# Reordering the output matmuls of the linear-attention groups: by row half outside, by chunk inside

**Profiler page.** One profiled execution on the slowest core, in us unless ns is written; L12 is line 12 of the kernel. 1 busy time (PEld: TensorE's weight loads), 2 busy tenths in 40 slices (PEclk: granted clock), 3 DMA queues, 4 the chain that ended last, 5 costly groups with the idle time before them and its releaser, 6 DMA issues.

```text
span 2781.0 us, 35088 instructions
## 1 busy us (share of the span) xinstructions
PE 2698.0 (97%) x14088; PEld 2202.9 (79%) x14088; DVE 1482.7 (53%) x2349; ACT 627.9 (23%) x1152; POOL 541.7 (19%) x468
## 2 busy tenths in 40 slices
PE   8999999999999999999999989999999999999998
PEld 3888888888888867877777777777778888888887
DVE  6645444344443474167655688867444444444444
ACT  4200000000000044243345688851110000000002
POOL 0065456465420000005420032220000000000001
PEclk9999999999999999999999999999999999999999
DMA  8112112222211122111233100025201111111112
GB/s 294 38 65 65 61 57 73 87 87 91 91 47 37 40 85 66 50 57 62 84 116 107 63 1 1 16 84 161 82 24 53 45 45 53 45 46 52 45 45 76
DMA packets 198289, 187.67 MB, mean 67 GB/s; under 512 B 7645, under 2 KB 149770, under 8 KB 198026
## 3 DMA queue, kind: packets, MB, share of 16 engines
q1 hardware_dynamic: 190160, 171.83, 19.4%
q10 hardware_dynamic: 7994, 13.97, 1.3%
HBM read 161.39 MB, written 24.38 MB: 67 GB/s over the span
## 4 chain that ended last, share of the span: by engine, by line
PE 86%; DVE 6%; ACT 4%; issue 2%; DMA 1%; ACTq 0%; POOL 0%; DVEq 0%; SPq 0%
PE psum L221 26%; PE psum L222 25%; PE psum L223 25%; DVE ptl L1995 2%; PE psum L1876 1%; ACT pth L1945 1%; PE psum L314 1%; ACT prob L1928 1%; PE psum L1500 1%; PE psum L1894 1%; PE psum L1893 1%; PE psum L408 1%; DVE wl L198 1%; PE psum L570 0%; DMA raw<-in_w_out_dram 0%
## 5 line engine op out<-in xcount | busy, mean ns | idle before, releaser
L221 PE MATMUL psum<-nh,wh 128*128 128x512 f32 (+2 forms) x1688 | 627.7, 372 | 1.4 <-DVE wl L198 1.4
L222 PE MATMUL psum<-nl,wh 128*128 128x512 f32 (+2 forms) x1688 | 613.8, 364 | 0.0
L223 PE MATMUL psum<-nh,wl 128*128 128x512 f32 (+2 forms) x1688 | 613.3, 363 | 0.0
L814 ACT ACTIVATE silu_a<-psum 128x512 f32<-128x512 f32 (+1 forms) x110 | 61.2, 556 | 1494.2 <-PE psum L223 1494.2
L196 DVE CAST wh<-raw 128x1024 fp32r<-128x1024 f32 (+1 forms) x173 | 122.4, 708 | 492.9 <-PE psum L223 492.8
L221 PEld LDWEIGHTS psum<-nh,wh 128*128 128x128 f32 (+1 forms) x1688 | 317.3, 188 | 65.9 <-issue 7.1
L222 PEld LDWEIGHTS psum<-nl,wh 128*128 128x128 f32 (+1 forms) x1688 | 317.2, 188 | 52.7 <-issue 4.1
L223 PEld LDWEIGHTS psum<-nh,wl 128*128 128x128 f32 (+1 forms) x1688 | 316.8, 188 | 52.3
L846 DVE SCALAR_TENSOR_TENSOR h<-psum,gates,h 128x512 f32<-128x512 f32 (+1 forms) x400 | 270.9, 695 | 155.9 <-PE psum L223 153.7
L221 PE MATMUL psum<-hidh,wh 128*128 128x512 f32 (+1 forms) x880 | 331.3, 376 | 11.1 <-DVE hidl L830 7.6
L222 PE MATMUL psum<-hidl,wh 128*128 128x512 f32 (+1 forms) x880 | 326.7, 371 | 0.0
(11 more groups left out here) (258 smaller groups left out, 3769.1 us busy)
## 6 DMA issues: line engine op xcount, KB each, us to landing
raw<-in_w_ffn_up_dram SPq DMA_DIRECT2D x88, 512.0 KB, 3.9
mod_part<-in_w_mod_dram SPq DMA_DIRECT2D x96, 256.0 KB, 4.2
raw<-in_w_ffn_down_dram SPq DMA_DIRECT2D x44, 512.0 KB, 3.7
raw<-in_w_in_dram SPq DMA_DIRECT2D x34, 512.0 KB, 3.9
mod_raw<-in_w_mod_dram SPq DMA_DIRECT2D x12, 1024.0 KB, 13.9
gates_saved<-staged ACTq DMA_DIRECT2D x40, 256.0 KB, 2.0
merge_gate<-gates_saved SPq DMA_DIRECT2D x8, 1024.0 KB, 5.2
x_rows<-in_x_dram SPq DMA_DIRECT2D x8, 512.0 KB, 8.1
```

What stands on the lines that cost most here:

```text
L221: pe.matmul(o, hi_w, hi_x, start=first, stop=False)
L222: pe.matmul(o, hi_w, lo_x, start=False, stop=False)
L223: return pe.matmul(o, lo_w, hi_x, start=False, stop=last)
L814: nc.scalar.activation(silu_a[:, c, 0:w], ps[c][:, 0:w], ACT.Silu).then_inc(self.a_free, 1)
```

**Timings so far.**

- median of 3 runs: 2778.81 us (2777.26 to 2782.8)
- the profiled execution's own time, and its span: 2782.8 us, 2781.0 us
- TensorE busy (PE): 2698.0 us, 97% of the span
- TensorE weight load (PEld): 2202.9 us, 79%
- VectorE, ScalarE, GpSimd busy: 53%, 23%, 19%
- chain that ended last: PE 86%, DVE 6%, ACT 4%
- granted TensorE clock, mean: 0.994

**Task.**

```
o_inter = einsum('bhcd,bhde->bhce', q * exp(b), s)      # state of the chunks before, per direction
o_intra = einsum('bhij,bhje->bhie', A, v)               # within the chunk
o       = o_inter + o_intra                             # forward + flipped backward
```

**Patch.** The loops around the output matmuls of a group are exchanged. Before, each chunk has the two heads' score matmuls, then for each direction the two heads' state matmuls, head after head. Now one head goes through all four chunks, each with its score matmul and its two state matmuls, and then the other head does. The matmuls, their operands, the accumulation of each output block and the semaphores are the same.

```diff
-            for cc in range(4):
-                ch, here = 4 * hf + cc, slice(cc * P, (cc + 1) * P)
-                for par in range(2):
-                    pe.matmul(ps[OUT_PAIR[par]][:, here], vtok(ch, 2 * t + par), scores[:, par, cc, :],
-                              start=True, stop=False)
-                for d in range(2):
-                    for par in range(2):
-                        r = slice(DK * par, DK * par + DK)
-                        mm = pe.matmul(ps[OUT_PAIR[par]][:, here], states[r, d, ch, t, :], qdec[r, d, here],
-                                       start=False, stop=(d == 1))
+            for par in range(2):
+                r = slice(DK * par, DK * par + DK)
+                for cc in range(4):
+                    ch = 4 * hf + cc
+                    o = ps[OUT_PAIR[par]][:, cc * P:(cc + 1) * P]
+                    pe.matmul(o, vtok(ch, 2 * t + par), scores[:, par, cc, :], start=True, stop=False)
+                    for d in range(2):
+                        mm = pe.matmul(o, states[r, d, ch, t, :], qdec[r, d, cc * P:(cc + 1) * P],
+                                       start=False, stop=(d == 1))
             mm.then_inc(g_oz, 1)
```

**Effect.** The kernel now needs 0.51% more time.

The changed kernel takes 2794.94 us (2788.24 to 2797.19), against 2778.81 (2776.15 to 2783.41) before, each the median of seven executions; the ratio is 1.0051, with a 95% interval of 1.0041 to 1.0061. On 2778.81 us that is 14.2 us more, 11.4 to 17.0. The two medians lie 16.1 us apart, but all nineteen executions of the changed kernel on record have a median of 2793.59, 14.8 us above, so the ratio's 14.2 is used here. The change makes the kernel slower by half a per cent.

The account below looks back on a forecast made before the run. The prediction took TensorE to bound the stretch: 3.34 us more per group, half from turns and half from lost pairs, 13.4 over four groups, less 1.4 swallowed by waits, 12.0 on 2778.8, giving 2790.8 us, range 2784 to 2795.

Parts of the forecast that it names:

- TensorE bounds the stretch: Between 1285 and 1445 us TensorE's only notable waits are 5.9 us for VectorE's ek tile; added instructions move the end.
- A turn costs 0.20 us: In a group's output matmuls, each switch between full-array and half-array records costs 0.20 us; eight extra turns, half of 3.34.
- Half records on one half take the full 0.11 us each: In the changed blocks, four same-half records have no neighbour to run beside: 0.44 us instead of 0.22.
- the prediction's rival: Same-half matmuls overlap too and turns cost nothing in short blocks: time stays at 2778.8 us; chance of same 0.09.
- A half record runs abreast only beside a neighbour on the other half: In a group's half-array work, two neighbours on opposite halves run abreast, 0.056 us each against 0.11.
- Waits swallow 1.4 us of the work: Of TensorE's 5.9 us of waits, 1.4 absorb added work, as VectorE's chain hangs partly on TensorE's results.
- the full sum of 13.4: Added TensorE work over four groups, 3.34 us each, before waits swallow any.
- the 12.0 that was forecast: Added time in us left of 13.4 over four groups after waits swallow 1.4.

**Why the prediction was right, and which step of it missed.**

The main cause of the slowdown: in the new order two full-array records and four half-array records of one head alternate, eight times in a group. So TensorE turns fifteen times instead of seven between the two shapes, at 0.20 us each. And the half-array records lose the partner on the other row half beside which they ran, so that each takes 0.11 us instead of 0.056, because the other head's records stand further on than TensorE reaches. A block of two full and four half records takes 1.06 us, and the stretch across a group grows from 6.16 to 9.47 us. Four groups make 13.2 us; the times give 14.2 us (11.4 to 17.0), a ratio of 1.0051.

**TensorE bounds the stretch: right.** The prediction held that what is added to TensorE's instruction stream moves the end. TensorE waited 5.9 us for VectorE's products before and 5.9 us after, and the 13.2 us that the trace adds on TensorE lie inside the interval of the times.

**A turn costs 0.20 us: right.** Four full records took 0.44 us behind full-array work and 0.64 behind half-array work before. With the turns doubled but the halves still alternating, a stage of four half records took 0.42 us, two pairs of 0.11 and a turn of 0.20, and the kernel took 2789.09 us against 2780.68, ratio 1.0028. The Trainium skill, "TensorEngine Tiling (Array Packing)", Key Properties, says that changing the tiling mode drains the engine; the 0.20 us at each turn agrees.

**Half records on one half take the full 0.11 us each: right.** With the order before kept and all state matmuls on the lower row half, eight records took 1.08 us instead of 0.65 with their turn, and the kernel took 2788.07 us against 2780.68, ratio 1.0026. With the cost of a turn this also answers the prediction's rival, that the time might not change at all. The two causes make about half of the cost each: 1.57 us a group from turns, after taking off two edge turns of that test, and 1.76 from lost pairs sum to 3.33, where the change shows 3.31.

**A half record runs abreast only beside a neighbour on the other half: right in its price, too narrow as a rule.** The prediction read the alternation of halves as the condition, two neighbours side by side. With only the order of heads exchanged inside a chunk, four records of one half stand ahead of four of the other, and the eight still took 0.65 us; the kernel took 2782.97 us against 2780.68, ratio 1.0004 with an interval that holds 1. So the condition is a distance. With eight half records of one head ahead of eight of the other, sixteen took 1.44 us without their turn, thirteen records' worth, so three pairs of eight ran abreast. With sixteen ahead of sixteen, and no full-array record between them, thirty-two took about 3.2 us without their turn, again three pairs, of sixteen. A run of one head's half records longer than about four thus costs the pairs by itself; the full-array records between the blocks cost the turns, and at the one place in a group where the two heads' blocks meet, with two full records between, nothing ran abreast either. The forecast came out because in the change the other head's records stand outside this reach; that the narrower condition gave the same price there was luck.

**Waits swallow 1.4 us of the work: this term missed.** Nothing was swallowed. The longest wait, 3.4 us some 28 us behind the first group, was 3.4 us after as well: it ends a chain that starts on TensorE behind the group, 20.3 us earlier in both profiles, so it moved along with the added work. The trace's 13.2 us bear out the full sum of 13.4 and not the 12.0 that was forecast; the times alone, with 11.4 to 17.0, hold both. Taking 1.4 us off put the forecast low: the measured 2794.94 us lies just under the top of the range, 2784 to 2795, and that it still lies inside was luck.

**What to carry to other kernels.**

Keep matmuls of one array shape together: here each change between full-array and half-array matmuls cost 0.20 us, nearly as much as two full float32 records of 128 columns. Let the two halves of the array alternate every few records: here half records ran two abreast with four of one half ahead of four of the other, and lost most pairs with eight ahead of eight. So put the loop over halves inside the run of half-height matmuls. Price such a reordering as 0.20 us for each added turn and 0.056 us for each half record that loses its partner. Check it in the chain of waits, since the busy rows of pipelined matmuls overlap.

**What the runs showed of the hardware.**

**Matmuls start out of program order across row halves.** With all state matmuls on one half, a matmul of the following score product, on the other half, started at 1295.95 us, ahead of the last state matmul at 1296.06. The reach seen was about four records: four ahead of four all paired, eight ahead of eight made three pairs. The Trainium skill, "TensorE: Matmul & The Clock Gate", in "The mechanism" of Part 3, says that matmuls start and end strictly in program order; the starts in this trace differ, and the measurement decides.

**The same wait was followed by a lower clock in one execution and not in another.** In the profile before, TensorE idled 3.41 us and then ran a stretch at a lower clock (timeline: start us, us, engine, line):

```profile
1325.39 1.16 PE L1500 MATMUL psum<-eq,ek 64*128 64x128 f32 x16 [3.41 <-DVE ek L1579]
...
1327.57 0.63 PE L221 MATMUL psum<-nh,wh 128*128 128x512 f32 x1
1328.00 0.63 PE L222 MATMUL psum<-nl,wh 128*128 128x512 f32 x1
```

In the profile after, it idled as long and kept the clock:

```profile
1326.41 1.16 PE L1499 MATMUL psum<-eq,ek 64*128 64x128 f32 x16 [3.41 <-DVE ek L1578]
...
1328.31 0.40 PE L221 MATMUL psum<-nh,wh 128*128 128x512 f32 x1
1328.54 0.39 PE L222 MATMUL psum<-nl,wh 128*128 128x512 f32 x1
```

The distance between matmuls is 0.43 us in the one and 0.23 in the other, about what the lower of the two clock levels, 1.2 against 2.4 GHz, gives. In the profiles of five further kernels, with other orders or operands of the output matmuls, a lower clock shows around the end of this wait too (3.39 to 3.41 us long, then a granted clock of 0.78 to 0.88 over 14 to 17 us); only the changed kernel's profile kept 1.00 there. What decides it these runs do not show. From the matmuls over the squares behind the first group to the next group's first output matmul, with the same work, the stretch took 34.15 us before and 32.55 after (windows: us, PE busy, granted clock, DMA share, GB/s):

```profile
1304.92:1339.07 34.15, 30.52 (x186) 0.95 0.26 84
```

```profile
1305.95:1338.50 32.55, 28.93 (x186) 1.00 0.26 86
```

So in this one pair of profiles 1.6 us of the 3.31 that the first group adds were hidden by clock alone. The nineteen executions of the changed kernel show the same spread, from 2788.24 us at a mean clock of 0.997 to 2797.19 at 0.994.
